# Moving three cache copies per layer out of the latent-attention stage and into the second feed-forward block

### What is the reference?

```python
def swiglu(x, wg, wu, wd):
    return (jax.nn.silu(x @ wg) * (x @ wu)) @ wd
...
    k_all = jnp.concatenate([past['swa_k'].astype(kb.dtype), kb], axis=1)
    v_all = jnp.concatenate([past['swa_v'].astype(vb.dtype), vb], axis=1)
...
    o_lat = latent_attention(q_lat, q_rope, ckv_all, krope_all, past['ckv'].shape[1])
...
    new_state = dict(ckv=ckv, krope=krope, swa_k=k_all[:, -keep:], swa_v=v_all[:, -keep:],
                     wkv=wkv_new, shift=shift_new)
...
    x = x + 0.5 * rmsnorm(swiglu(h, P['f1_wg'][l], P['f1_wu'][l], P['f1_wd'][l]), P['n_f1_post'][l])
    h = rmsnorm(x, P['n_mix_pre'][l])
    mixed, new_state = token_mixing(h, pos, past, keep, l, P)
    x = x + rmsnorm(mixed, P['n_mix_post'][l])
    h = rmsnorm(x, P['n_f2_pre'][l])
    x = x + 0.5 * rmsnorm(swiglu(h, P['f2_wg'][l], P['f2_wu'][l], P['f2_wd'][l]), P['n_f2_post'][l])
```

### What does the change do?

Where the 16 copies of a layer are issued.

Before, f2 issues a copy in gate and up units 2, 5 and 8 and in steps 0 and 2 of the down projection. After, it issues one in units 1, 3, 5, 7 and 9 and in steps 0, 1 and 2. The latent stage issues none; the wait for the weights of branch b, which stood between its second and third copy, goes with them. The f1 list and the three copies after the input projection stay.

```diff
@@ -175,8 +175,8 @@
 ALL_STEPS = FULL_UNITS * KD + 5 * UNIT_STEPS
-COPY_GU, COPY_DOWN = (2, 5, 8), (0, 2)
-COPY_AT = (5, 8, 11)
+COPY_GU, COPY_DOWN = {"f1": (2, 5, 8), "f2": (1, 3, 5, 7, 9)}, {"f1": (0, 2), "f2": (0, 1, 2)}
+COPY_AT = (5, 8)
@@ -739,7 +739,7 @@
                 def copied_in_ffn(f, first):
-                    for i, n in enumerate([u - 1 for u in COPY_GU] + [10 + p for p in COPY_DOWN]):
+                    for i, n in enumerate([u - 1 for u in COPY_GU[f]] + [10 + p for p in COPY_DOWN[f]]):
                         pool.wait_ge(S["gu_prod"], 7 * (SUMS0[f] + n) + P5_)
                         copied(first + i, first + i + 1)
@@ -763,9 +763,6 @@
                     if b == 0:
                         pool.wait_ge(S["sws_done"], NB)
                     elif b == 1:
-                        copied(COPY_AT[1], COPY_AT[2] - 1)
-                        pool.wait_ge(*landed(("br", "b")))
-                        copied(COPY_AT[2] - 1, COPY_AT[2])
                         pool.wait_ge(S["prompt_mm"], 2 * H + 16)
                         pool.wait_ge(S["ml_prep"], 1)
@@ -788,7 +785,7 @@
-                copied_in_ffn("f2", COPY_AT[2])
+                copied_in_ffn("f2", COPY_AT[1])
                 pool.wait_ge(s_copy, l * (16 * 2 * NB) + TABLE + 16 * 2 * NB)
```

### What did one profiled run look like?

The page is one execution under the profiler, slowest core; times in us unless marked ns, Lnnn a source line. Parts: engine busy times, 40 slices in busy tenths (PEclk is TensorE's granted clock), DMA queues, the critical chain, the costliest instruction groups (busy, mean ns, idle before and its releaser), DMA issues.

```text
span 2452.1 us, 57379 instructions
## 1 busy us (share of the span) xinstructions
PE 2401.8 (98%) x25348; PEld 2018.9 (82%) x25348; DVE 1303.7 (53%) x2825; ACT 563.2 (23%) x1237; POOL 67.9 (3%) x92
## 2 busy tenths in 40 slices
PE   8999999999999999999999999999999999999998
PEld 7999966766667778999999998667666677799998
DVE  5663553455543563766376645544554336546654
ACT  2110231133432232111121102311344223231111
POOL 0000000000000110000000000000000002000000
PEclk9999999999999999999999999999999999999999
DMA  8767673244987554667857586622549774536764
GB/s 277 242 188 241 208 252 97 72 142 147 399 313 253 163 208 138 206 206 224 251 179 228 176 274 226 205 72 72 186 171 400 278 249 171 199 110 218 244 210 156
DMA packets 260871, 505.89 MB, mean 206 GB/s; under 512 B 9808, under 2 KB 198736, under 8 KB 245648
## 3 DMA queue, kind: packets, MB, share of 16 engines
q1 hardware_dynamic: 251920, 330.77, 41.0%
q0 software_dynamic: 8704, 171.45, 19.4%
HBM read 491.89 MB, written 140.85 MB: 258 GB/s over the span
## 4 chain that ended last, share of the span: by engine, by line
PE 90%; DMA 4%; ACT 2%; DVE 2%; issue 1%; PEld 1%; POOL 0%; SPq 0%; DVEq 0%; ACTq 0%; POOLq 0%
PE ps L805 85%; PE ps L808 5%; DMA big<-in_cache_swa_k_dram 3%; DMA ring<-in_w_in_dram 1%; PEld ps L805 1%; DMA ring<-in_cache_mla_krope_dram,pidx 0%; DVE reg L2263 0%; ACT reg L2001 0%; ACT big L2087 0%; DVE reg L2337 0%; ACT reg L2087 0%; DVE x L2255 0%; DMA x<-in_xT_dram 0%; DVE ring L2796 0%; DVE big L2724 0%
## 5 line engine op out<-in xcount | busy, mean ns | idle before, releaser
L805 PE MATMUL ps<-reg 128*128 128x160 f32 (+11 forms) x4648 | 501.1, 291 | 1.6 <-DVE reg L2342 1.6
L805 PEld LDWEIGHTS ps<-reg 128*128 128x128 f32 (+5 forms) x4648 | 442.4, 162 | 32.7 <-issue 22.8
L805 PE MATMUL ps<-reg,ring 128*128 128x160 f32 (+2 forms) x3072 | 455.6, 305 | 0.0
L805 PE MATMUL ps<-h,ring 128*128 128x320 f32 (+3 forms) x2016 | 441.1, 373 | 10.8 <-ACT h L1798 8.5
L805 PEld LDWEIGHTS ps<-reg,ring 128*128 128x128 f32 (+1 forms) x3072 | 426.3, 189 | 11.3 <-issue 0.7
L805 PEld LDWEIGHTS ps<-h,ring 128*128 128x128 f32 (+2 forms) x2016 | 323.0, 189 | 93.8 <-issue 20.7
L805 PE MATMUL ps<-ring,h 64*64 64x512 f32 (+5 forms) x2816 | 249.7, 429 | 7.7 <-ACT reg L2001 2.8
L805 PE MATMUL ps<-big,ring 128*128 128x160 f32 (+2 forms) x1824 | 199.8, 279 | 0.5
L805 PEld LDWEIGHTS ps<-big,ring 128*128 128x128 f32 (+2 forms) x1824 | 189.0, 171 | 13.1 <-issue 7.0
L805 PEld LDWEIGHTS ps<-ring,h 64*64 64x64 f32 (+2 forms) x2816 | 120.5, 136 | 65.2 <-issue 47.4
L805 PE MATMUL ps<-big,reg 32*64 32x256 f32 (+8 forms) x2144 | 128.8, 347 | 1.5 <-issue 1.4
(11 more groups left out here) (341 smaller groups left out, 2656.5 us busy)
## 6 DMA issues: line engine op xcount, KB each, us to landing
out_o_swa_k_s_dram<-in_cache_swa_k_dram POOLq DMA_DIRECT2D x16, 4080.0 KB, 15.6
out_o_swa_v_s_dram<-in_cache_swa_v_dram POOLq DMA_DIRECT2D x16, 4080.0 KB, 15.3
ring<-in_w_in_dram SPq DMA_DIRECT2D x30, 2048.0 KB, 8.9
ring<-in_f_wd_dram SPq DMA_DIRECT2D x32, 1408.0 KB, 7.2
ring<-in_f_wg_dram SPq DMA_DIRECT2D x42, 1024.0 KB, 5.6
ring<-in_f_wu_dram SPq DMA_DIRECT2D x42, 1024.0 KB, 8.9
big<-in_cache_swa_k_dram SPq DMA_DIRECT2D x32, 1024.0 KB, 8.8
ring<-in_cache_swa_v_dram SPq DMA_DIRECT2D x32, 1024.0 KB, 7.6
```

Of the source, the lines that this page charges most:

```text
L805: return pe.matmul(out, lhsT, rhs, start=first, stop=last, skip_group_check=True)
```

### How fast was the old version?

| | us |
|---|---|
| time, median of 3 launches | 2447.59 (2446.31 to 2450.77) |
| the profiled launch, its own time | 2453.89 |
| its span in the profile | 2452.1 |
| TensorE (PE) busy | 2401.8 (98% of the span) |
| VectorE (DVE) busy | 1303.7 (53%) |
| ScalarE (ACT) busy | 563.2 (23%) |
| GpSimd (POOL) busy | 67.9 (3%) |
| DMA, queue q0 (copies and gathers) | 171.45 MB, 19.4% of the 16 engines' span |
| DMA, queue q1 (loads and small stores) | 330.77 MB, 41.0% |

### Faster or slower?

Change in run time: +0.53%.

The kernel after takes 2457.80 us (median of 16 launches, 2452.76 to 2471.05), the kernel before 2446.97 us in the same comparison (16 launches, 2443.06 to 2452.82). The ratio is 1.0053, 95% interval 1.0039 to 1.0067: slower by 10.8 us, above the range of 2444 to 2451.5 us.

A forecast was written before the change was run, and what follows sets the result against it. The prediction took TensorE to bound the kernel before and after the move. Its terms, 0 us gained in the latent stage, 0 for the gather behind and 0 lost in f2, gave 2447.5 us, range 2444 to 2451.5 us.

The forecast's parts named there:

- the latent stage gives nothing: Latent stage: taking three copies per layer away gains 0 us, as TensorE is busy 45.00 of 45.00 us there.
- one copy in two units instead of three leaves the queue free about half the time: Gate and up units of f2: the added copies leave the queue free about half the time; 0 us lost.
- the 7.4 us that it put on a down weight load: Down projection of f2: the down weights need 7.4 us each.
- steps 0 and 2 already share with a copy: Down projection of f2: weight loads already share with copies, and at most 0.12 us of TensorE's time is lost.
- The copy of step 1 fits between the others: Down projection of f2: a step takes about 21 us, a copy 15.5 us, so step 1's fits before step 2's.
- The rival: In f2, step 1's copy doubles step 2's 7.4 us weight loads: 2 x 5 = 10 us, 2457 us; chance 0.07.

### Why was the prediction wrong?

The forecast was no change, 2447.5 us, as the sum of 0 us gained in the latent stage and 0 us lost in f2. The kernel after took 2457.80 us against 2446.97 us, 10.8 us more.

**The cause.** Each of two copies that the change puts into f2 delays a weight load that VectorE and TensorE need soon. With neither of them (both put back into the latent stage, the other six of f2 in units 1, 3, 5, 7 and steps 0, 2) the kernel took 2447.11 us, ratio 0.9997 to before. Moving the copy of gate and up unit 8 to unit 9, and nothing else, took 2457.68 us, ratio 1.0037 (1.0024 to 1.0050): most of the 1.0053 that the whole change measured. Adding the copy of down step 1, and nothing else, gave 1.0013 and 1.0015 on two chips, with single launches some 10 us up. With step 1's copy but without unit 9's the kernel after took 2459.88 us on one chip, 11.6 us above before there, and 2451.93 us on another, 4.4 us above. In the traced launch of the kernel after the 8.8 us lost in f2 are all unit 9's: TensorE did not wait at step 1's loads. How the 10.8 us of the median divide between the two copies is not shown, as step 1's part changes with the chip or the occasion. The two together fit the 16 launches of the kernel after: nine from 2452.8 to 2458.0 us, where only the stall of unit 9 need be in it, and seven from 2462.0 to 2471.1 us.

**Right: the latent stage gives nothing.** The prediction put 0 us on taking the copies away there, because TensorE was busy 45.00 of 45.00 us beside them. After, the DMA share of that stretch fell from 0.83 to 0.25, and the stage took 202.56 and 202.63 us in place of 202.60 and 203.02.

**Wrong: "one copy in two units instead of three leaves the queue free about half the time", so the gate and up units lose nothing.** This step is the one that failed first. A share of the queue says nothing on one load with a date, and the 7.4 us that it put on a down weight load were a median of eight, of which the two issued behind a copy had taken 16.7 and 15.1 us. The second down weight unit was issued at 1123.7 us in the kernel before, landed in 6.8 us, and VectorE began its sums at 1135.36 us: the load had 11.7 us. A copy in unit 8 ends just ahead of it; one in unit 9 begins 3.8 us before it, the load takes 16.5 us, VectorE waits 4.91 us, and TensorE loses 3.1 us in three pieces. The chain from the end of the latent stage to the end of f2 grew from 310.69 to 314.16 us in the first layer and to 316.03 us in the second, where the granted clock also fell. Both numbers could be had from the trace of the kernel before: the room of 11.7 us, and the price, since there the first down weight unit, issued 3.8 us behind the copy of unit 8, took 16.7 us and only had time enough that nobody waited.

**Wrong: "steps 0 and 2 already share with a copy", so step 1 can.** The copy of step 1 fits between the others, as forecast: it is issued at 1175.92 us and the next at 1196.84 us in the kernel after. But the two steps were no measure for it: in the trace of the kernel before, the load behind the copy of step 0 took 15.1 us and TensorE did not wait for it, and behind the copy of step 2 no down weights are loaded. The weight unit loaded beside the copy of step 1 is one of the last two, for the last down step; it goes from 7 or 8 us to between 14.9 and 16.7 us, and the last unit is issued behind it, 3.6 us ahead of the copy of step 2. In the kernel before, with no copy in step 1, that last unit landed in 6.8 and 6.9 us although the copy of step 2 came on the way. Where the earlier of the two took up to 16.0 us, the last still landed in about 8.5 us; where it took 16.2 us or more, the last took 15 to 20 us. Then TensorE stood for 3.3 to 8.5 us, and the next product took 5.2 to 6.2 us instead of 3.15 (in the launch with 8.5 us at a granted clock of 0.50, the level of 1.2 GHz). That launches above 2455 us are 1 of 11 on one chip and 5 of 12 on another, with this copy added and nothing else, fits an edge that is some tenths of a microsecond wide; what moves the landing from launch to launch stays open.

**The rival had the price, in part by luck.** The prediction's strongest counter-case was 2457 us: the copy in step 1 doubles the 7.4 us of a down weight load, some 4 us are lost there per layer and 1 us in the gate and up units, 2 x 5 us. The mechanism came out, a load doubled by a copy. The split did not: in the traced launch the place of the copy in unit 9 cost 3.5 and 5.3 us and step 1 nothing, and step 1's copy delays the weights of the last step and not those of step 2. That the sum still meets 2457.80 us is luck. Its chance of 0.07 was far too low.

**Not the number of copies as such.** All eight copies in f2 with the gate and up copies in units 1, 2, 4, 6 and 8 gave launches at 2443.7 and 2447.1 us, as before, and eight of 12 above 2455 us; the one of these that was traced shows step 1's collision. Six copies in units 1, 2, 3, 4, 6 and 8, with none in step 1, took 2456.01 us; in its trace four copies in a row kept a load of gate and up weights out for 33.5 us, and f2 lost 6.9 us in the two layers. An order of eight copies in f2 that is as quick as before in every launch was not found.

### What carries over to other kernels?

Before a background transfer is moved, list the loads that are in flight at its new place, and for each the time from its issue to its first use; compare that with its landing beside such a transfer, which the trace often holds already at a place where it did no harm. A median landing (7.4 and 8.0 us here) and the span of one launch (2452.1 and 2452.2 us) can look unchanged while one load in eight goes over its date. Where a load passes its date by tenths of a microsecond, the loss comes in some launches only, so a cause is judged by several launches on more than one chip.

### What did the runs show of the hardware that was not expected?

A load in small packets hardly moves while a big copy runs. The second down weight load, issued 3.8 us behind the copy of unit 9, landed at 1137.7 us, 5.2 us behind the end of the copy (1117.46 plus 15.0 us), when alone it takes 6.8. From 1121.6 to 1130 us the copy's queue moved 46 packets, 3.00 MB, and the queue of the loads 16 packets, 0.01 MB; from 1130 us to the landing the loads moved 2855 packets, 1.45 MB. In the run with four copies one behind the other in units 1 to 4, a load of gate and up weights landed at 1063.3 us, about as the fourth copy ended (1045.81 plus 16.8). The copies themselves are hardly slowed: 15.0 us in the first case and at most 16.9 us in the second, against a median of 15.5 us in the kernel before. A copy moved its 4.18 MB in 80 packets, while the down weights go in packets of some 0.5 KB. The Trainium skill, page "DMA: Bandwidth & Descriptors", section "Queues, rings and completion order", says that a DMA engine takes turns between its queues one whole packet at a time; the packets that the profile counts do not show turns of one for one, with 46 of the copy to 16 of the loads in the stretch above, and 59 to 250 from 1032 to 1042 us in the run with four copies in a row. No run with smaller packets in the copy was made, so that the size of the packets is the reason is argued and not shown.

Short stalls cost more than their length. After 3.2 us of stalls in three pieces within 10 us, in the second layer of the kernel after, the granted clock from 2360 to 2365 us was 0.72 and a product took 4.70 us in place of 3.26; after 8.54 us idle it was 0.50. In the first layer the same three stalls were followed by a clock of 1.00. In the run that only moves a copy from unit 8 to unit 9 it was 1.00 in both layers, and in the run of the kernel after without step 1's copy 0.80 and 0.71, so stalls of this kind lowered the clock in three of six layers. The Trainium skill, page "TensorE: Matmul & The Clock Gate", section "Part 1: The HAM clock gate", says that an idle TensorE falls to 1.2 GHz; the trace agrees, with the 0.50 after the stall of 8.54 us.
